# The modulation's columns made on VectorE beside the gates and the networks' first part, instead of on GpSimd

## Chip, cores and metric

One core of a Trainium2 chip runs the program. The metric is the device time of one execution in microseconds (us); less is better.

## The reference

Two transformer blocks follow each other on 512 tokens of width 1024, in float32. The first block has two layers, each with a gated pair of mixers (banded attention and a short convolution) and a gated network of width 2816. The second block has four attention mixers and a convolved network; its norms and residuals are scaled and shifted by a modulation that depends on a condition vector `c` alone:

```python
# first block, each of two layers
h = rms_norm(x, g_pre_mix[l]); z = h @ w_in[l]
q, k, v, cb, cc, cx, ga, gb = jnp.split(z, splits, axis=-1)
y_attn = band_attention(q, k, v, attn_sink[l]) @ w_attn_proj[l]
y_conv = (cb * short_conv(cc * cx, conv_w[l])) @ w_conv_proj[l]
mix = (sigmoid(ga) * y_attn + sigmoid(gb) * y_conv) @ w_out[l]
x = x + rms_norm(mix, g_post_mix[l])
f = (silu(h @ w_gate[l]) * (h @ w_up[l])) @ w_down[l]      # h = rms_norm(x, g_pre_ffn[l])
x = x + rms_norm(f, g_post_ffn[l])
# second block
mod = silu(c) @ ada_w + ada_b          # (1, 1024) @ (1024, 6144): 48 columns of 128
sh_a, sc_a, gt_a, sh_m, sc_m, gt_m = jnp.split(mod, 6, axis=-1)
h = rmsnorm(x, norm_mix_g) * (1.0 + sc_a) + sh_a
```

The product `silu(c) @ ada_w` is called the modulation. It needs nothing of the first block, so its 48 columns of 128 numbers can be made at any time while the first block runs.

## The kernel before

**Tiles.** Everything is kept transposed: 1024 features lie on 128 partitions in eight groups, 512 tokens along the free dimension. All large weights are cut into tiles of 1024x128 numbers (512 KB). SyncE (SP) loads them in the order of a list, `STREAM`, into a ring of `RING` = 5 slots, the tile `WR`. `load(place)` first waits until the tile five places earlier is used up, and SP's queue is in order, so a load that waits holds up the loads behind it.

**A tile's way.** ScalarE (ACT) rounds a tile to `WH` (`split_hi`, L747), VectorE (DVE) puts the rest `WR - WH` into the slot itself (`split_lo`, L1187), and TensorE (PE) makes three matmuls for each of the tile's eight groups of 128 features (L364 to L366), 24 in all, into one of two banks that take turns. `split_hi` and `split_lo` of a tile stand two tiles ahead (`AHEAD`) in the programs of ACT and DVE. Every engine runs its own program in the order in which it is written, with semaphores between them. In each program a function `chunk` runs over the eight groups of a tile; `late()` takes the next entry of a list of postponed work at groups 2, 4 and 6, and `done` is what the engine does with the bank when the tile is finished.

**Stages of a layer.** `qkv`; the convolution (tiles cc, cx, cb for each of eight pairs) with the banded attention woven in; the gates (ga, gb, ya, yc for each of eight j); the mixers' output (`out`, 8 tiles); the network's first part `ffn` (gate and up for each of 22 j); `down` (24 tiles). In `ffn`, for one j: when gate is done DVE multiplies its bank into CV (`ffn_gate`, L1441), ACT applies silu (L890), GpSimd (POOL) multiplies by RX (L1898); when up is done DVE multiplies (`ffn_up`, L1447), ACT rounds (`cut_f`, L894), DVE subtracts (L1453). ACT's order for one j is: round the next gate's weights, round the next up's weights, silu, `cut_f`. At the end of `out` and of `down`, `mean_of_out` (L501, L503) takes the mean of squares in the bank `misc`, which the modulation uses too.

**The modulation.** Weight tiles ("ada", idx) stand in the same list and ring: in each layer one behind each convolution pair, one behind each `out` tile, one behind each `down` column. POOL multiplies the tile by `CS` = silu(c) and adds the eight groups up in four instructions (L1874, L1877, L1879, L1883) into `MP`, 128x128 (`modulation`). PE multiplies `MP` by a column of ones (`modulate`, L429; a float32 matmul is recorded twice) and DVE copies the column from the bank into `MOD` (`modulated`, L1276). POOL's own order is: in the convolution, multiply by RX (L1888), then the modulation; in `out` and `down`, the modulation, then a sum of squares (L1864).

Of the kernel before, what the change touches and what calls it, by code (L numbers as in the profile page):

```python
# [11 lines left out]
P = 128  # L12
# [11 lines left out]
LATE_AT = 2, 4, 6  # L24
EPS = 1e-6
# [6 lines left out]
STREAM = []  # L32
for _l in range(LAYERS):
    STREAM += [("k", _l, t) for t in range(2)] + [("v", _l, t) for t in range(2)] + [("q", _l, j) for j in range(KT)]
    for _j in range(KT):
        STREAM += [("cc", _l, _j), ("cx", _l, _j), ("cb", _l, _j), ("ada", _l * 24 + _j)]
    for _j in range(KT):
        STREAM += [("ga", _l, _j), ("gb", _l, _j), ("ya", _l, _j), ("yc", _l, _j)]
    for _j in range(KT):
        STREAM += [("out", _l, _j), ("ada", _l * 24 + KT + _j)]  # L40
    for _j in range(FT):
        STREAM += [("gate", _l, _j), ("up", _l, _j)]
    for _j in range(KT):
        STREAM += [("down", _l, _j, k) for k in range(3)] + [("ada", _l * 24 + 2 * KT + _j)]
for _m in range(3):
    STREAM += [("z", 4 * _m + j) for j in range(4)] + [("v2", 2 * _m + j) for j in range(2)]
STREAM += [("z", 12 + j) for j in range(4)] + [("kvc",), ("v2", 6), ("fg",)]
STREAM += [("phi", j) for j in range(4)]
STREAM += [("mixed", j) for j in range(KT)]
for _j in range(FT):  # L50
    STREAM += [("gate2", _j), ("val2", _j)]
for _j in range(KT):
    STREAM += [("down2", _j, k) for k in range(3)]
NCH = len(STREAM) + 1
PLACE = {name: i for i, name in enumerate(STREAM)}
GEMM = [name for name in STREAM if name[0] != "ada"]
# [272 lines left out]
def tensor_program(e, m, c):  # L329
# [101 lines left out]
    def convolution(l, i):  # L431
        for pair in (2 * i, 2 * i + 1):
# [3 lines left out]
            later(lambda pair=pair: modulate(l * 24 + pair))  # L436
# [68 lines left out]
    def out_of_mixers(l):  # L505
        for o in range(KT):
            whole(chunk(("out", l, o), m.MH, m.ML,
                        ready=(lambda k: e.wait_ge(*c.at("mix", l, k))) if o == 0 else None))
            later(lambda o=o: modulate(l * 24 + KT + o))
        late()  # L510
        mean_of_out(2 * l)

    def ffn(l):
# [4 lines left out]
        for j in range(2, FT):  # L518
            whole(chunk(("gate", l, j), m.HH, m.HL))
            whole(chunk(("up", l, j), m.HH, m.HL))  # L520

    def down(l):
        for o in range(KT):
# [6 lines left out]
            later(lambda o=o: modulate(l * 24 + 2 * KT + o))  # L530
        late()
# [638 lines left out]
def vector_program(e, m, c):  # L1170
# [19 lines left out]
    def chunk(name, done=None, nk=KT, split_at=0):  # L1190
# [82 lines left out]

    def modulated(idx):
# [34 lines left out]
    def after_conv(l, pair):  # L1309
        modulated(l * 24 + pair)  # L1310
        cut_u(l, pair)

    def convolution(l, i):
        for pair in (2 * i, 2 * i + 1):
# [3 lines left out]
            later(lambda pair=pair: after_conv(l, pair))  # L1318
# [81 lines left out]
    def gates(l):  # L1400
        for j in range(KT):
            whole(chunk(("ga", l, j), lambda: gate_in(l, j, 0, "ga", l, j)))
# [28 lines left out]
    def out_of_mixers(l):  # L1431
        for o in range(KT):
            whole(chunk(("out", l, o), lambda: copy_out(2 * l, o, "out", l, o)))
            later(lambda o=o: modulated(l * 24 + KT + o))
        late()
# [19 lines left out]
    def ffn(l):  # L1455
# [11 lines left out]
        for j in range(2, FT):  # L1467
            whole(chunk(("gate", l, j), lambda: ffn_gate(l, j)))
            whole(chunk(("up", l, j), lambda: ffn_up(l, j)))

    def down(l):
        for o in range(KT):
# [3 lines left out]
            later(lambda o=o: modulated(l * 24 + 2 * KT + o))  # L1476
        late()
# [33 lines left out]
    e.wait_ge(*c.at("misc_free", "mod", 47))  # L1511
# [334 lines left out]
def pool_program(e, m, c):  # L1846
# [20 lines left out]
    def modulation(idx):  # L1867

        place = PLACE["ada", idx]
        w = m.WR[:, place % RING, :, :]  # L1870
        e.wait_ge(*c.at("landed", place))
        if idx == 0:
            e.wait_ge(*c.at("cond"))
        e.tensor_tensor(w, w, m.CS[:, :].unsqueeze(2).to_broadcast([P, KT, P]), ALU.mult).then_inc(  # L1874
            *c.up("ada", ("ada_product", idx)))
# [299 lines left out]
```

## Time and profile before

| what | us |
|---|---|
| median of 3 runs (2908.06 to 2910.29) | 2908.93 |
| the profiled execution | 2907.51 |
| its span | 2905.7 |
| PE busy in it | 2675.1 (92%) |
| DVE / ACT / POOL busy | 1395.3 / 915.5 / 385.2 |

| stage (of the profiled span) | first layer | second layer |
|---|---|---|
| qkv | 94.3 | 94.2 |
| convolution and attention | 265.2 | 265.5 |
| gates | 174.9 | |
| out | 56.4 | 53.9 |
| ffn | 256.9 | 258.8 |
| down | 121.5 | |

The profile is one execution; its span is 1.8 us below that execution's device time. PE is busy in 92% of it, but matmuls overlap in the records, so what a stage costs is read from its length and from the waits in it. The stages' borders are where the last matmul of a stage's last tile ends.

### The profile page before, as it was taken

What the parts mean: (1) busy time and instruction counts of PE and PEld (TensorE: products, weight loads), DVE (VectorE), ACT (ScalarE), POOL (GpSimd) and SP (SyncE); (2) the same over time, 40 slices, a digit from 0 to 9 for tenths busy, and PEclk for the clock granted to TensorE, in tenths of its full rate; (3) what the DMA queues carried; (4) which work ended last, traced back from release to release, by engine and by line L of the source; (5) the groups of instructions that cost most, each with busy time, mean ns of one, the idle gap of its engine ahead of it and who ended that gap; (6) DMA issues with size and microseconds to landing.
All of it is one profiled execution on the core that took longest, in us unless ns stands there. A gap on an engine that the chain in (4) does not pass through costs nothing.

```text
span 2905.7 us, 29433 instructions
## 1 busy us (share of the span) xinstructions
PE 2675.1 (92%) x11163; PEld 2075.5 (71%) x11163; DVE 1395.3 (48%) x2442; ACT 915.5 (32%) x1521; POOL 385.2 (13%) x304
## 2 busy tenths in 40 slices
PE   8888899989999898989998999989977777899999
PEld 6666688768888676667876888867764444688887
DVE  5666644354433566664434444344334656455532
ACT  3233322242222323333223222234333434333321
POOL 0012200511124102110024111430000000100000
PEclk9999999999999999999999999999976676999999
DMA  4212233423334221122333332333210000123332
GB/s 138 66 58 66 71 97 95 130 83 98 95 109 138 87 73 59 59 73 89 100 110 101 95 101 94 131 116 113 85 58 1 0 1 0 58 88 101 95 113 91
DMA packets 67210, 242.16 MB, mean 83 GB/s; under 512 B 7510, under 2 KB 7766, under 8 KB 67072
## 3 DMA queue, kind: packets, MB, share of 16 engines
q1 hardware_dynamic: 65088, 234.44, 25.1%
q0 software_dynamic: 832, 3.75, 0.4%
q8 instruction: 91, 1.49, 0.2%
q10 hardware_dynamic: 1152, 2.10, 0.2%
q14 instruction: 47, 0.39, 0.0%
HBM read 238.12 MB, written 2.13 MB: 83 GB/s over the span
## 4 chain that ended last, share of the span: by engine, by line
PE 83%; DVE 10%; ACT 2%; issue 2%; DMA 2%; POOL 1%; POOLq 0%; SPq 0%; DVEq 0%; ACTq 0%
PE bank L364 23%; PE bank L365 23%; PE bank L366 23%; PE bank L461 3%; PE bank L473 2%; DMA WR<-in_weights 2%; PE bank L452 2%; PE bank L675 1%; PE bank L381 1%; DVE WL L1187 1%; PE bank L646 1%; PE bank L632 1%; ACT WH L747 1%; DVE TG L1356 1%; PE bank L640 1%
## 5 line engine op out<-in xcount | busy, mean ns | idle before, releaser
L364 PE MATMUL bank<-HH,WH 128*128 128x512 f32 x2088 | 908.8, 435 | 32.1 <-DVE HL L1211 24.4
L366 PE MATMUL bank<-HH,WL 128*128 128x512 f32 x2088 | 821.3, 393 | 0.0
L365 PE MATMUL bank<-HL,WH 128*128 128x512 f32 x2088 | 821.2, 393 | 0.0
L1187 DVE TENSOR_TENSOR WL<-WR,WH 128x1024 fp32r<-128x1024 f32 x393 | 490.9, 1249 | 488.9 <-ACT WH L747 488.3
L747 ACT ACTIVATE WH<-WR 128x1024 fp32r<-128x1024 f32 x393 | 414.5, 1055 | 758.4 <-PE bank L366 657.3
L364 PEld LDWEIGHTS bank<-HH,WH 128*128 128x128 f32 x2088 | 396.5, 190 | 139.8 <-issue 54.6
L365 PEld LDWEIGHTS bank<-HL,WH 128*128 128x128 f32 x2088 | 397.0, 190 | 100.9 <-issue 18.4
L366 PEld LDWEIGHTS bank<-HH,WL 128*128 128x128 f32 x2088 | 396.0, 190 | 84.9
L364 PE MATMUL bank<-FH,WH 128*128 128x512 f32 x528 | 206.6, 391 | 0.0
L366 PE MATMUL bank<-FH,WL 128*128 128x512 f32 x528 | 205.7, 390 | 0.0
L365 PE MATMUL bank<-FL,WH 128*128 128x512 f32 x528 | 205.5, 389 | 0.0
L1874 POOL TENSOR_TENSOR WR<-WR,CS 128x1024 f32<-128x1024 f32 x48 | 91.1, 1899 | 346.7 <-DMA WR<-in_weights 346.7
L1898 POOL TENSOR_TENSOR CV<-CV,RX 128x512 f32<-128x512 f32 x44 | 78.3, 1779 | 431.4 <-ACT CV L890 431.4
L366 PEld LDWEIGHTS bank<-FH,WL 128*128 128x128 f32 x528 | 99.1, 188 | 20.8
L364 PEld LDWEIGHTS bank<-FH,WH 128*128 128x128 f32 x528 | 99.2, 188 | 20.3
L365 PEld LDWEIGHTS bank<-FL,WH 128*128 128x128 f32 x528 | 99.2, 188 | 19.9
L461 PE MATMUL bank<-KT,QS 128*128 128x256 f32 (+1 forms) x256 | 96.5, 466 | 16.9 <-DVE ST L1338 16.7
L473 PE MATMUL bank<-SCR,VZ 128*128 128x256 f32 (+1 forms) x256 | 91.0, 442 | 22.4 <-DVE SCR L1322 22.4
L1888 POOL TENSOR_TENSOR CV<-CV,RX 128x512 f32<-128x512 f32 x16 | 27.6, 1728 | 624.5 <-DVE CV L1296 624.5
L675 PE MATMUL bank<-SCR,VS 128*128 128x512 f32 (+3 forms) x160 | 74.0, 558 | 22.4 <-DVE SCR L1322 14.5
L1447 DVE TENSOR_TENSOR CV<-CV,bank 128x512 f32<-128x512 f32 x44 | 30.3, 688 | 122.7 <-PE bank L366 122.5
L894 ACT ACTIVATE FH<-CV 128x512 fp32r<-128x512 f32 x44 | 27.8, 632 | 189.9 <-DVE CV L1447 189.9
(296 smaller groups left out, 3246.3 us busy)
## 6 DMA issues: line engine op xcount, KB each, us to landing
WR<-in_weights SPq DMA_DIRECT2D x441, 512.0 KB, 3.5
xT<-in_x SPq DMA_DIRECT2D x8, 256.0 KB, 6.8
out_x<-xT ACTq DMA_DIRECT2D x8, 256.0 KB, 3.8
WINN<-bias_vectors POOLq DMA_DIRECT2D x1, 1824.0 KB, 7.6
WIND<-bias_vectors POOLq DMA_DIRECT2D x1, 1024.0 KB, 11.7
AUX<-in_aux SPq DMA_DIRECT2D x1, 768.0 KB, 9.1
AUX<-in_aux POOLq DMA_DIRECT2D x1, 384.5 KB, 3.5
WIND<-bias_vectors POOLq DMA_DIRECT2D x1, 256.0 KB, 11.6
```

Source lines behind the costliest of these rows:

```text
L364: e.matmul(bank, hi, hi_x[:, k0 + k, :], start=first and k == 0, stop=False)
L365: e.matmul(bank, hi, lo_x[:, k0 + k, :], start=False, stop=False)
L366: mm = e.matmul(bank, lo, hi_x[:, k0 + k, :], start=False, stop=last and k == nk - 1)
L452: tr = e.transpose(bank[:, at:at + P], src, m.ident)
L461: e.matmul(m.sb[q % 2][:, 0:w], m.QS[:, a, P * q:P * q + P], m.KK[:, t, k0:k0 + w], start=True, stop=True).then_inc(*c.up("scored", ("scor ...
L473: e.matmul(m.ob[:, BAND_START[k]:BAND_START[k] + w], m.VZ[:, 2 * t + a, k, :], m.PT[:, BAND_OFF[k]:BAND_OFF[k] + w], start=a == 0 and k == ...
L675: e.matmul(m.ob[:, P * k:S], m.VS[:, a, k, :], m.PT[:, CAUSAL_POFF[k]:CAUSAL_POFF[k] + w], start=n == 0 and k == 0 and kind != "nsa", stop ...
L747: e.activation(m.WH[:, n % SPLIT, :, :], m.WR[:, place % RING, :, :], ACT.Copy).then_inc(*c.up("split_hi", ("hi", n)))
L1187: e.tensor_tensor(m.WL[:, r, :, :], m.WR[:, r, :, :], m.WH[:, s, :, :].bitcast(F32), ALU.subtract).then_inc(*c.up("split_lo", ("lo", n)))
L1447: e.tensor_tensor(sil, sil, bank_of("up", l, j), ALU.mult).then_inc(*c.up("f_in", ("f_in", l, j), ("acc_free", "up", l, j)))
L1874: e.tensor_tensor(w, w, m.CS[:, :].unsqueeze(2).to_broadcast([P, KT, P]), ALU.mult).then_inc(*c.up("ada", ("ada_product", idx)))
L1898: e.tensor_tensor(sil, sil, m.RX, ALU.mult).then_inc(*c.up("silu_normed", ("silu", l, j)))
```

## The change

The modulation's columns leave POOL. DVE makes one in eight instructions: a multiplication by a column of `CS` (TENSOR_SCALAR), then seven times multiply and add (SCALAR_TENSOR_TENSOR), each 128x128 and each waiting for the one ahead of it. It does so at group 4 (`COLUMN_AT`) of the tiles ga (j of 1 to 7), of the first `out` tile, and of the `ffn` tiles gate 2 to 17, behind that tile's `split_lo`. PE's product and DVE's copy come at group 4 of the tile behind. The loads move too: a modulation tile is loaded behind each yc tile, and behind the up tiles 1 to 16; convolution, `out` and `down` have none any more. `RING` stays 5. The array of weights in memory keeps its order (`TILES`).

```diff
+COLUMN_AT = 4
-STREAM = []
+TILES = []                       # as STREAM before, the order in memory
+ADA_FFN = 2 * KT
+def load_order():
+    out, l = [], 0
+    for name in TILES:
+        if name[0] == "ada":
+            continue
+        out.append(name)
+        if name[0] == "yc":
+            out.append(("ada", 24 * name[1] + name[2]))
+        elif name[0] == "up" and 1 <= name[2] <= ADA_FFN:
+            out.append(("ada", 24 * name[1] + KT + name[2] - 1))
+    return out
+STREAM = load_order()
 # tensor_program
-            later(lambda pair=pair: modulate(l * 24 + pair))                 # convolution
             whole(chunk(("ga", l, j), m.HH, m.HL))
+            if j:
+                later(lambda: None, lambda j=j: modulate(l * 24 + j - 1))
             whole(chunk(("gb", l, j), m.HH, m.HL))
-            later(lambda o=o: modulate(l * 24 + KT + o))                     # out
-        late()
+            if o == 0:
+                later(lambda: None, lambda: modulate(l * 24 + KT - 1))
         mean_of_out(2 * l)
             whole(chunk(("gate", l, j), m.HH, m.HL))
+            if j <= ADA_FFN + 1:
+                later(lambda: None, lambda j=j: modulate(l * 24 + KT + j - 2))
             whole(chunk(("up", l, j), m.HH, m.HL))
-            later(lambda o=o: modulate(l * 24 + 2 * KT + o))                 # down
-        late()
         mean_of_out(2 * l + 1)
 # vector_program
+            if k == COLUMN_AT and column is not None:
+                modulation(column)
+    def modulation(idx):
+        place = PLACE["ada", idx]
+        w = m.WR[:, place % RING, :, :]
+        e.wait_ge(*c.at("landed", place))
+        if ADA_BEFORE[idx] is not None:
+            e.wait_ge(*c.at("misc_free", "mod", ADA_BEFORE[idx]))
+        else:
+            e.wait_ge(*c.at("cond"))
+        e.tensor_scalar(m.MP[:, :], w[:, 0, :], m.CS[:, 0:1], None, ALU.mult).then_inc(*c.up("ada", ("ada_part", idx, 0)))
+        for k in range(1, KT):
+            e.wait_ge(*c.at("ada_part", idx, k - 1))
+            e.scalar_tensor_tensor(m.MP[:, :], w[:, k, :], m.CS[:, k:k + 1], m.MP[:, :], ALU.mult, ALU.add).then_inc(
+                *c.up("ada", ("ada_part", idx, k), *([("ada_sum", idx)] if k == KT - 1 else [])))
-            whole(chunk(("gate", l, j), lambda: ffn_gate(l, j)))
+            whole(chunk(("gate", l, j), lambda: ffn_gate(l, j),
+                        column=l * 24 + KT + j - 2 if j <= ADA_FFN + 1 else None))
+            if j <= ADA_FFN + 1:
+                later(lambda: None, lambda j=j: modulated(l * 24 + KT + j - 2))
 # pool_program: modulation() and its calls are gone
-        e.tensor_tensor(w, w, m.CS[:, :].unsqueeze(2).to_broadcast([P, KT, P]), ALU.mult)
 # sync_program
-        e.dma_start(m.WR[:, r, :, :], m.d["weights"][place])
+        e.dma_start(m.WR[:, r, :, :], m.d["weights"][TILE[name]])
```

On DVE, in the middle of `ffn`, two j stood so before (WL is `split_lo`, CV<-bank `ffn_gate`, CV<-CV,bank `ffn_up`, FL its rest):

```order
L1187 TENSOR_TENSOR WL<-WR,WH 128x1024
L1441 TENSOR_TENSOR CV<-bank,RX 128x512
L1187 TENSOR_TENSOR WL<-WR,WH 128x1024
L1447 TENSOR_TENSOR CV<-CV,bank 128x512
L1453 TENSOR_TENSOR FL<-CV,FH 128x512
L1187 TENSOR_TENSOR WL<-WR,WH 128x1024
L1441 TENSOR_TENSOR CV<-bank,RX 128x512
```

The same place of the changed program, where MP is the column being made and MOD the finished one:

```order
L1211 TENSOR_TENSOR WL<-WR,WH 128x1024
L1309 TENSOR_SCALAR MP<-WR,CS 128x128
L1312 SCALAR_TENSOR_TENSOR MP<-WR,CS,MP 128x128 x7
L1480 TENSOR_TENSOR CV<-bank,RX 128x512
L1211 TENSOR_TENSOR WL<-WR,WH 128x1024
L1317 COPY MOD<-bank 128x1
L1486 TENSOR_TENSOR CV<-CV,bank 128x512
L1492 TENSOR_TENSOR FL<-CV,FH 128x512
L1211 TENSOR_TENSOR WL<-WR,WH 128x1024
```

The eight instructions of a column now stand between the splitting of the next gate's weights and the reading of this gate's bank. On POOL, the convolution and the start of `out` stood so before (two of eight pairs):

```order
L1888 TENSOR_TENSOR CV<-CV,RX 128x512
L1874 TENSOR_TENSOR WR<-WR,CS 128x1024
L1877 TENSOR_TENSOR WR<-WR 128x512
L1879 TENSOR_TENSOR WR<-WR 128x256
L1883 TENSOR_TENSOR MP<-WR 128x128
L1888 TENSOR_TENSOR CV<-CV,RX 128x512
```

The whole first layer on POOL in the changed program:

```order
L1910 TENSOR_TENSOR CV<-CV,RX 128x512 x8
L1895 MEMSET QS 128x512
L1904 TENSOR_TENSOR QS<-QS,SCR 128x512 x7
L1918 TENSOR_TENSOR CV<-CV,RX 128x512 x22
L1895 MEMSET QS 128x512
```

POOL keeps the multiplications by RX and the sums of squares, and nothing of the modulation.

## Rows read from the trace of the kernel before

**Rows 1.** Windows: stretch, length, busy PE, PEld, DVE, ACT, POOL, granted clock, DMA.

```profile
94.30:359.50 265.20, 235.35 (x1009) 177.09 (x1008) 172.40 (x394) 89.37 (x215) 48.18 (x40) 0.96 0.19 62
534.40:590.80 56.40, 48.33 (x207) 37.98 (x205) 19.04 (x25) 14.09 (x17) 39.55 (x35) 0.97 0.44 140
1503.80:1557.70 53.90, 46.69 (x206) 36.76 (x204) 18.24 (x25) 14.15 (x18) 38.20 (x33) 1.00 0.47 147
590.80:847.70 256.90, 250.62 (x1080) 203.40 (x1080) 115.03 (x134) 83.51 (x109) 41.35 (x25) 0.99 0.29 92
```

**Rows 2.** Timeline of POOL, DVE and ACT in ffn, first layer: start, length, instruction.

```profile
702.58 1.82 POOL L1898 TENSOR_TENSOR CV<-CV,RX 128x512 f32<-128x512 f32 x1 [9.06 <-ACT CV L890]
...
706.31 0.69 DVE L1447 TENSOR_TENSOR CV<-CV,bank 128x512 f32<-128x512 f32 x1 [3.06 <-PE bank L366]
707.09 0.63 ACT L894 ACTIVATE FH<-CV 128x512 fp32r<-128x512 f32 x1 [4.58 <-DVE CV L1447]
707.63 1.05 ACT L747 ACTIVATE WH<-WR 128x1024 fp32r<-128x1024 f32 x1
708.71 1.23 DVE L1187 TENSOR_TENSOR WL<-WR,WH 128x1024 fp32r<-128x1024 f32 x1 [0.26 <-ACT WH L747]
...
711.81 1.06 ACT L747 ACTIVATE WH<-WR 128x1024 fp32r<-128x1024 f32 x1 [3.13 <-PE bank L366]
712.78 0.61 ACT L890 ACTIVATE CV<-CV 128x512 f32<-128x512 f32 x1
713.46 1.82 POOL L1898 TENSOR_TENSOR CV<-CV,RX 128x512 f32<-128x512 f32 x1 [9.06 <-ACT CV L890]
```

**Rows 3.** Chain that ended last, one turn in out: start, length, what.

```profile
547.76 4.62 DMA WR<-in_weights
...
552.40 1.07 ACT WH L747
...
554.93 0.46 POOL MP L1883
```

**Rows 4.** Timeline of DVE and POOL in the convolution's first and second pair.

```profile
104.64 1.28 DVE L1356 TENSOR_SCALAR SCR<-SCR,ST 128x256 f32<-128x256 f32 x4
...
119.33 3.96 DVE L1356 TENSOR_SCALAR TG<-TG,ST 128x256 f32<-128x256 f32 x3
123.21 0.55 DVE L1356 TENSOR_SCALAR CV<-CV,ST 128x256 f32<-128x256 f32 x1
...
119.02 1.90 POOL L1874 TENSOR_TENSOR WR<-WR,CS 128x1024 f32<-128x1024 f32 x1
```

**Rows 5.** Timeline of PE behind them, with the idle time ahead and its releaser.

```profile
122.53 0.44 PE L452 MATMUL bank<-CO,TG 128*128 128x128 f32 x2 [2.35 <-DVE TG L1356]
...
125.83 1.19 PE L461 MATMUL bank<-KT,QS 128*128 128x256 f32 x2 [2.16 <-DVE ST L1338]
```

**Rows 6.** Windows of PE from one such wait to the next: length, busy, granted clock, DMA.

```profile
125.83:191.13 65.30, 57.99 (x252) 0.97 0.20 65
191.13:257.80 66.67, 59.84 (x253) 0.94 0.20 64
```

**Rows 7.** Chain that ended last, end of out in the first layer.

```profile
590.86 0.61 ACT SCR L871
...
592.37 1.13 PE bank L501 x2
593.49 0.87 PE bank L503 x2
```

**Rows 8.** DVE groups by line and form; MP's matmuls; the page's DMA issues.

```profile
L1704 DVE TENSOR_SCALAR TT<-TT,ST 128x128 f32<-128x128 f32 x2 | 0.6, 280 | 0.0
L1706 DVE SCALAR_TENSOR_TENSOR SCR<-CV,ST,SCR 128x128 f32<-128x128 f32 x2 | 0.7, 351 | 0.1
...
L429 PE MATMUL bank<-ONEB,MP x96: 164/246/250, 134.8 to 1937.8; 128*128 128x1 f32 x96
...
WR<-in_weights SPq DMA_DIRECT2D x441, 512.0 KB, 3.5
```

More of the change, by code:

```diff
@@ L37 @@
     for _j in range(KT):
-        STREAM += [("ga", _l, _j), ("gb", _l, _j), ("ya", _l, _j), ("yc", _l, _j)]
+        TILES += [("ga", _l, _j), ("gb", _l, _j), ("ya", _l, _j), ("yc", _l, _j)]
     for _j in range(KT):
-        STREAM += [("out", _l, _j), ("ada", _l * 24 + KT + _j)]
+        TILES += [("out", _l, _j), ("ada", _l * 24 + KT + _j)]
     for _j in range(FT):
-        STREAM += [("gate", _l, _j), ("up", _l, _j)]
+        TILES += [("gate", _l, _j), ("up", _l, _j)]
     for _j in range(KT):
-        STREAM += [("down", _l, _j, k) for k in range(3)] + [("ada", _l * 24 + 2 * KT + _j)]
+        TILES += [("down", _l, _j, k) for k in range(3)] + [("ada", _l * 24 + 2 * KT + _j)]
@@ L45 @@
 for _m in range(3):
[L46 to L49, printed above, removed]
+    TILES += [("z", 4 * _m + j) for j in range(4)] + [("v2", 2 * _m + j) for j in range(2)]
+TILES += [("z", 12 + j) for j in range(4)] + [("kvc",), ("v2", 6), ("fg",)]
+TILES += [("phi", j) for j in range(4)]
+TILES += [("mixed", j) for j in range(KT)]
@@ L50 @@
 for _j in range(FT):
-    STREAM += [("gate2", _j), ("val2", _j)]
+    TILES += [("gate2", _j), ("val2", _j)]
 for _j in range(KT):
-    STREAM += [("down2", _j, k) for k in range(3)]
-NCH = len(STREAM) + 1
+    TILES += [("down2", _j, k) for k in range(3)]
+NCH = len(TILES) + 1
+TILE = {name: i for i, name in enumerate(TILES)}
+ADA_FFN = 2 * KT
[10 more added lines that the diff above has]
+    return out
@@ L55 @@
+STREAM = load_order()
 PLACE = {name: i for i, name in enumerate(STREAM)}
+_ADA = [name[1] for name in STREAM if name[0] == "ada"]
+ADA_BEFORE = {idx: _ADA[i - 1] if i else None for i, idx in enumerate(_ADA)}
 GEMM = [name for name in STREAM if name[0] != "ada"]
@@ L1188, in split_lo, with chunk @@
             *c.up("split_lo", ("lo", n)))
-    def chunk(name, done=None, nk=KT, split_at=0):
+    def chunk(name, done=None, nk=KT, split_at=0, column=None):
         for k in range(nk):
@@ L1432, in out_of_mixers @@
         for o in range(KT):
-            whole(chunk(("out", l, o), lambda: copy_out(2 * l, o, "out", l, o)))
-            later(lambda o=o: modulated(l * 24 + KT + o))
-        late()
+            whole(chunk(("out", l, o), lambda: copy_out(2 * l, o, "out", l, o), column=None if o else l * 24 + KT - 1))
+            if o == 0:
+                later(lambda: None, lambda: modulated(l * 24 + KT - 1))
         add_out(2 * l, N["gate", l, 0], lambda k: m.small("g_post_mix", l * KT + k),
@@ L1900, in pool_program @@
         for o in range(KT):
-            modulation(l * 24 + 2 * KT + o)
             if o < KT - 1:
@@ L1921, in pool_program @@
         add_square_of_out(4, o)
-_ADA = [name[1] for name in STREAM if name[0] == "ada"]
-ADA_BEFORE = {idx: _ADA[i - 1] if i else None for i, idx in enumerate(_ADA)}
 def sync_program(e, m, c):
@@ L1937, in load @@
                 e.wait_ge(*c.at("done", N[before]))
-        e.dma_start(m.WR[:, r, :, :], m.d["weights"][place]).then_inc(*c.up(f"landed{r}", ("landed", place), by=16))
+        e.dma_start(m.WR[:, r, :, :], m.d["weights"][TILE[name]]).then_inc(*c.up(f"landed{r}", ("landed", place), by=16))
     e.dma_start(m.SM[:, :], m.d["small"]).then_inc(*c.up("ld_small", ("loaded", "small"), by=16))
```

35 lines of the change are left out of this document (7 added, 28 removed).

## The prediction, made before the changed kernel ran

> **What bounds the kernel now.** I read the windows by stage first [rows 1]. The reader should compare a stage's length with its matmuls. In ffn the same POOL instruction returns after 713.46 - 702.58 = 10.88 us [rows 2], and PE makes one gate tile and one up tile in that time, so a tile of 24 matmuls costs 5.44 us. Forty-four tiles are 239.4 of ffn's 256.9 us; the rest is its start. ffn is bound by PE and nothing waits long there. Eight out tiles are 43.5 us, but the two out stages last 56.4 and 53.9 us: something else bounds them. The convolution has 265.2 us for 24 tiles and the attention; PE waits in it for DVE, 2.35 and 2.16 us in one turn of two pairs [rows 5], and the granted clock is below full, 0.96 of 2.4 GHz on average [rows 1].
>
> Next I read the chain that ended last, in out. A turn goes from one load of weights to POOL's last addition into MP, which frees a slot: 547.76 to 554.93 and 0.46 us more [rows 3], 7.6 us in place of 5.44. It is a ring: the slot of a modulation tile, the load into it, ACT's rounding, DVE, POOL, the slot again. The question for the change is whether it opens this ring, and whether it closes one elsewhere.
>
> **What the change removes.** *The ring in out.* Without modulation tiles each load waits for a tile of matmuls used five places earlier. The stages come to 8 x 5.44 us and one PE product of 0.25 us [rows 8], 43.8 us: 12.6 and 10.1, together **-22.7**. What could be late next is ACT's square of the bank (0.61 us [rows 7]) and DVE's copy of it, which have the 5.44 us until the bank's next turn, so nothing.
>
> *The end of out and down.* ACT starts on the last tile's bank at 590.86, but the mean's first matmul only starts at 592.37, behind DVE's copies of the bank and of the last column, because it shares the modulation's bank; the second follows at 593.49 [rows 7]. Without a column there the first starts with ACT's square (0.61 us, shorter than the matmul's 1.13), and the second right behind it: 592.37 - 590.86 = 1.51 us, at four places (two layers, out and down): **-6.0**.
>
> *POOL beside DVE in the convolution.* Four DVE multiplications take 1.28 us while POOL is idle, and 3.96 + 0.55 = 4.51 us while POOL multiplies modulation tiles [rows 4]; each first one starts and ends with POOL's instructions. POOL's multiplication by RX ahead of it stays. The 3.2 us less arrive at PE, because both its waits there are for this chain of DVE [rows 5]; the first wait (2.35) goes, the second (2.16) shrinks to about 1.3. This happens in one turn of two pairs, eight times in two layers: **-25.8**.
>
> *The clock behind it.* Two turns with the same work differ: 66.67 us at a mean granted clock of 0.94, 65.30 at 0.97 [rows 6]. The clock took (0.06 x 66.67) - (0.03 x 65.30) = 2.0 us more from the one, which became 1.37 us longer: two thirds of clock time lost is time lost. Over a layer's convolution 0.04 x 265.2 = 10.6 us are lost [rows 1], so 7.1 us on the path. It fell to the lower level of 1.2 GHz after such waits of over 2 us. In the second out stage PE's waits of about 1 us (46.69 busy of 53.90) left it at 1.00 [rows 1]. With the shorter waits that stay I take it as not falling: **-14.2**, with 0 and -21.2 as bounds.
>
> *PE's products.* There are 48 before and after, each about 0.25 us of PE [rows 8]. Of before, 32 lay on PE-bound stretches (convolution, down), of after 14 in the gates; those in out and in ffn are counted with their rings. 18 x 0.25: **-4.5**.
>
> **What it adds.** *A column on DVE* is one multiplication of 280 ns and seven of 351 ns, both of this very shape [rows 8]. Each waits for the one ahead; I add 0.03 us per hand-over (a transfer that ended at 552.38 released ACT at 552.40 [rows 3]). 0.28 + 7 x 0.351 + 7 x 0.03 = 2.95 us. Bounds: 2.45 if all eight cost 280 and hand-overs are kept near 0.03, 3.2 with 0.06 per hand-over.
>
> The Trainium skill (VectorE: DVE Perf Modes, section "The TRN2 errata") has a row of 58 cycles plus one per element from SBUF to SBUF, and itself says that it is too low. By it 128 elements take 194 ns, a column some 1.8 us, and the time about 2884 us by the sum below. The row of 351 ns decides.
>
> *In the gates* a column costs nothing. In the tile ga DVE has four instructions of 0.69 us and an ACT rounding of 0.63 left from the tile before, then a split of 1.23 [rows 2] and the column: it ends about 7.4 us after the tile began, and reads ga's bank 2 us late. That bank is needed at 10.9. PE's product stands at 5.44 + 2.72 = 8.2, 0.8 us behind the column. If that cover were gone, each microsecond would cost 14.
>
> *In ffn* this is the place that decides. There the list is now modulation tile, gate, up, modulation tile, and so on. Five places behind the modulation tile of j stands the up tile of j+1. So its load waits until the column of j is done. What waits for that load: ACT rounds its weights ahead of silu of j, in order. silu feeds POOL, POOL feeds ffn_up, that feeds cut_f, and ACT rounds the gate weights of j+2 only behind cut_f. DVE splits these weights, and the next column stands behind that split. This is a closed ring, and PE is not in it. Its length from rows 2 and 8:
> - column's end to SP 0.03, load 3.5, to ACT 0.03;
> - ACT rounds, to silu: 712.78 - 711.81 = 0.97; to POOL: 713.46 - 712.78 = 0.68; POOL 1.82, to DVE 0.05;
> - ffn_up to cut_f: 707.09 - 706.31 = 0.78; to ACT's rounding 0.54; to DVE's split 1.08; split 1.23; column 2.95.
>
> Together 13.66 us against 10.88. PE then stands at group 4 of each up tile until the column is there; by 3.1 us after a column it ends the up tile, by 11.2 it stands at the next product, so it waits some 2.4 us. The first column ends 3.5 + 0.06 + 1.08 + 1.23 + 2.95 = 8.8 us after gate 2 began, fifteen turns follow, and 3.1 us remain of up 17: 8.8 + 15 x 13.66 + 3.1 = 216.8 us, against 16 x 10.88 = 174.1. That is 42.7 us in a layer, **+85.4** in two. From gate 18 on there is no column and PE sets the pace again. If the clock falls in these waits, PE's own 11.2 us grow into the 2.4 us of waiting first, so that I charge nothing. Bounds of the turn: 13.2 with the short column, 14.8 with a load that takes 4.62 as in rows 3 (there another one was under way; here the one issued just ahead is that of a gate, landed by then).
>
> **The sum.** -22.7 - 6.0 - 25.8 - 14.2 - 4.5 + 85.4 = +12.2 us. The profiled execution took 2907.51, which gives 2919.7; the median is 1.4 above it, so **2921 us**.
>
> **Rivals.**
> - *The ring in ffn closes but is short enough (the other side).* The total is zero at a turn of about 13.3 us and 5.8 us lower at 13.1. A column of 2.45 us gives 13.16 and 2905, no change that a measurement tells; at 2.35 or below it is faster. For it: the hand-overs in one engine are estimated. Against it: the 351 ns are of the same operation and form.
> - *A column far shorter still:* if each dependent instruction started while the one ahead drains, so that eight took 1.8 us, the turn is 12.5 us and the time 2884. Against it: the same 351 ns. The errata row of the Trainium skill's page named above would give such a column.
> - *The ring does not hold PE at all:* the loads come early enough and ffn keeps 10.88 us. Then only 32 products of 0.25 are added: -73.2 + 8, about 2843. For it: the load has two tiles' time in the list. Against it: every step above stands in an engine's order, and out shows such a ring working.
> - *The convolution's clock stays low:* the DVE time is saved but the level falls as before: 2935.
> - *The load is the slow one of two:* a turn of 14.8 us, 18 us more a layer: 2957.
>
> **How the numbers follow.** Forecast case (turn 13.4 to 14.0, clock regained) 46%; low clock 15%; slow load 6%; short column 20%, of which two thirds come out within 0.2%; a column of 1.8 us 5%; no ring 8%. Runs of this kernel lie within about 0.1% of each other, so 0.2% (5.8 us) is what can be told from no change. Slower: 0.63; same: 0.17; faster: 0.20. The range leaves out the slow load above and, below, no ring and the column of 1.8 us, 2 in 10: 2895 to 2945. The likeliest case alone gives 2912 to 2930.
>
> **What the profile will show.** Right: in ffn the gates' DVE reading returns every 13.7 us for gates 2 to 17 and every 10.9 from 18; PE waits about 2.4 us at the product with MP, and SP's loads wait for DVE's column; ffn lasts about 300 us, out about 44, each convolution about 243; the four DVE multiplications take 1.3 us in every pair; the mean's first matmul starts with ACT's last square. Wrong: a turn near 11 us in ffn, or a column under 2.4 us; waits of over 2 us left in the convolution, or its clock still at 0.96; PE waiting at the product in the gates.

## The result, and the profile after

The changed kernel took 2930.57, 2932.84 and 2939.88 us, the kernel before 2908.49 (median of four) beside it: a ratio of 1.0088, 95% interval [1.0067, 1.011]. It is slower, as forecast, and inside the range, but by about 26 us and not by 12. A fourth execution, of 3421.78 us at a granted clock of 0.73 in place of 0.95, is left out of this and of the table of the loads, though it stands in the median of 2936.36 us from which the expectations below start. The profiled execution is the shortest, 2930.57 us with a span of 2928.7.

The stages, taken as ahead (from last matmul to last matmul), account for its 23.0 us over the span before:

| stage | before, two layers | after | difference | forecast |
|---|---|---|---|---|
| convolution | 265.2 + 265.5 | 244.2 + 244.3 | -42.2 | -44.0 |
| gates | 174.9 + 174.9 | 175.9 + 175.9 | +2.0 | +3.5 |
| out | 56.4 + 53.9 | 47.3 + 47.2 | -15.8 | -22.7 |
| ffn: from up 1 to up 17 | 174.1 + 174.1 | 223.1 + 223.6 | +98.5 | +85.4 |
| ffn: the rest | 82.8 + 84.7 | 81.9 + 81.3 | -4.3 | -3.0 |
| down | 121.5 + 121.5 | 119.7 + 119.7 | -3.6 | -4.0 |
| qkv | 94.3 + 94.2 | 95.5 + 92.1 | -0.9 | -1.5 |
| second block, up to its mixers | 220.9 | 216.5 | -4.4 | -1.5 |
| its mixers and `mixed` | 373.4 | 367.1 | -6.3 | 0 |

The last column holds the forecast's own terms: the 32 products of 0.25 us that leave the convolution and down stand in those rows, and the ends of out and down (4 x 1.51) in the starts of the stages behind them.

The windows of the changed kernel (stretch, length, busy time of PE, PEld, DVE, ACT, POOL, granted clock, DMA): the first convolution, both out stages, both ffn stages; then one turn in ffn in two pieces, and the end of the second out tile.

```profile
95.50:339.70 244.20, 225.40 (x995) 170.37 (x996) 158.96 (x387) 89.31 (x215) 14.28 (x9) 1.00 0.17 52
515.60:562.90 47.30, 45.68 (x196) 37.35 (x195) 21.66 (x27) 13.81 (x17) 9.15 (x7) 0.96 0.32 101
1500.00:1547.20 47.20, 45.58 (x195) 37.28 (x194) 21.66 (x27) 13.81 (x17) 9.15 (x7) 0.96 0.31 101
562.90:868.00 305.10, 270.21 (x1110) 213.50 (x1109) 157.09 (x278) 83.92 (x109) 39.23 (x23) 0.95 0.31 104
1547.20:1852.10 304.90, 272.52 (x1109) 215.42 (x1109) 157.07 (x277) 83.83 (x109) 39.24 (x23) 0.94 0.31 104
...
694.73:701.25 6.52, 6.52 (x16) 5.19 (x17) 1.71 (x3) 1.58 (x2) 0.68 (x1) 0.50 0.49 163
701.25:709.30 8.05, 7.90 (x35) 6.20 (x33) 5.32 (x13) 1.69 (x2) 1.12 (x1) 1.00 0.18 66
...
525.42:530.25 4.83, 4.83 (x16) 3.89 (x17) 1.65 (x3) 0.39 (x1) 0.00 (x0) 0.68 0.65 221
```

Against [rows 1] the reader should see three things. The convolution is 21 us shorter at a clock of 1.00 instead of 0.96. ffn is 48 us longer, with DVE's busy time 42 us higher and POOL's about as it was (39.2 us, 41.4 before). Its clock, 0.99 before, is 0.95, because in about every second turn PE falls to the lower level (0.50 of 2.4 GHz) behind its wait. The stretch from 694.73 to 701.25 is one of the longest of these falls; most last about half as long.

The chain that ended last in the changed kernel shows one whole turn of the ring in ffn (start, length, what):

```profile
709.31 3.86 DMA WR<-in_weights
...
713.20 1.06 ACT WH L771
714.26 0.53 ACT CV L914
...
714.86 1.82 POOL CV L1918
...
716.77 0.70 DVE CV L1486
...
717.55 0.04 ACT FH L918
...
718.09 1.05 ACT WH L771
...
719.16 0.04 DVE WL L1211
719.20 1.11 issue
720.31 0.29 DVE MP L1309
...
723.32 4.19 DMA WR<-in_weights
```

A load of up weights is followed by ACT's rounding, silu, POOL, ffn_up on DVE, cut_f on ACT, the rounding of the next gate weights, their split, the eight instructions of the column, and at 723.32 by the next up load. PE does not occur in this turn: 14.01 us against the 10.88 of [rows 2]. In 27 of the 30 turns of the two layers, the time of the turn less its up load is 10.15 us, to within 0.02: the load, which varies from 3.4 to 4.3 us, sets the length of the turn one for one. The waits in ffn of the first layer say the same (who waits for whom: sum, times, longest), first PE's, then SP's:

```profile
PE bank L452 <- DVE MP L1312: 29.8, 16, 2.9
...
SPq L1953 <- DVE MP L1312: 153.4, 16, 10.6
```

PE waits at the product with MP in all 16 tiles, 1.9 us on average; SP's queue waits for the column 16 times, 9.6 us on average.

In out, the chain of the changed kernel shows why its stages are 3.5 us above 43.8:

```profile
519.12 1.07 ACT WH L771
...
520.22 0.03 DVE WL L1211
...
521.36 0.29 DVE MP L1309
...
522.06 1.28 DVE MP L1312
...
525.42 0.35 PE bank L452 x2
```

The one column left there stands behind a split that waits for ACT (a table load of 1.28 us and a rounding ahead of it), one of its instructions takes 1.28 us in place of 0.36, and PE waits 1.6 us for it; then the clock falls, 0.68 in the stretch behind it (windows above).

### The profile page after: what moved, and what is told of

It is laid out like the page before. It is cut to its first block, busy times and chain, and to the rows that moved or that the text cites. A ratio compares the mean times of both kernels' runs of the same rounds, so it can differ in the third digit from the quotient of the medians.

```text
span 2928.7 us, 29625 instructions
## 1 busy us (share of the span) xinstructions
PE 2680.8 (92%) x11163; PEld 2076.8 (71%) x11163; DVE 1491.9 (51%) x2826; ACT 917.0 (31%) x1521; POOL 158.8 (5%) x112
## 4 chain that ended last, share of the span: by engine, by line
PE 74%; DVE 13%; ACT 4%; issue 4%; DMA 3%; POOL 1%; POOLq 0%; SPq 0%; DVEq 0%; ACTq 0%
PE bank L387 20%; PE bank L389 20%; PE bank L388 20%; DMA WR<-in_weights 3%; DVE MP L1312 3%; PE bank L483 2%; ACT WH L771 2%; PE bank L495 2%; PE bank L474 2%; PE bank L699 1%; POOL CV L1918 1%; PE bank L404 1%; DVE WL L1211 1%; PE bank L670 1%; PE bank L656 1%
## 5 line engine op out<-in xcount | busy, mean ns | idle before, releaser
L387 PE MATMUL bank<-HH,WH 128*128 128x512 f32 x2088 | 919.4, 440 | 32.0 <-DVE HL L1237 24.3
L1211 DVE TENSOR_TENSOR WL<-WR,WH 128x1024 fp32r<-128x1024 f32 x393 | 489.0, 1245 | 555.4 <-ACT WH L771 555.2
L1312 DVE SCALAR_TENSOR_TENSOR MP<-WR,CS,MP 128x128 f32<-128x128 f32 x336 | 120.1, 358 | 11.9
L1918 POOL TENSOR_TENSOR CV<-CV,RX 128x512 f32<-128x512 f32 x44 | 77.5, 1762 | 535.6 <-ACT CV L914 535.6
L483 PE MATMUL bank<-KT,QS 128*128 128x256 f32 (+1 forms) x256 | 89.7, 437 | 13.5 <-DVE ST L1375 13.3
L699 PE MATMUL bank<-SCR,VS 128*128 128x512 f32 (+3 forms) x160 | 72.8, 550 | 22.7 <-DVE SCR L1359 14.9
L1904 POOL TENSOR_TENSOR QS<-QS,SCR 128x512 f32<-128x512 f32 x36 | 46.7, 1297 | 662.7 <-ACT SCR L895 627.2
L840 ACT ACTIVATE SCR<-bank 128x256 f32<-128x256 f32 (+1 forms) x104 | 46.5, 447 | 103.9 <-PE bank L474 103.8
L495 PEld LDWEIGHTS bank<-SCR,VZ 128*128 128x128 f32 x256 | 47.0, 188 | 41.6 <-DVE SCR L1359 29.4
```

Source lines behind the costliest of these rows:

```text
L387: e.matmul(bank, hi, hi_x[:, k0 + k, :], start=first and k == 0, stop=False)
L483: e.matmul(m.sb[q % 2][:, 0:w], m.QS[:, a, P * q:P * q + P], m.KK[:, t, k0:k0 + w], start=True, stop=True).then_inc(*c.up("scored", ("scor ...
L495: e.matmul(m.ob[:, BAND_START[k]:BAND_START[k] + w], m.VZ[:, 2 * t + a, k, :], m.PT[:, BAND_OFF[k]:BAND_OFF[k] + w], start=a == 0 and k == ...
L699: e.matmul(m.ob[:, P * k:S], m.VS[:, a, k, :], m.PT[:, CAUSAL_POFF[k]:CAUSAL_POFF[k] + w], start=n == 0 and k == 0 and kind != "nsa", stop ...
L1211: e.tensor_tensor(m.WL[:, r, :, :], m.WR[:, r, :, :], m.WH[:, s, :, :].bitcast(F32), ALU.subtract).then_inc(*c.up("split_lo", ("lo", n)))
L1312: e.scalar_tensor_tensor(m.MP[:, :], w[:, k, :], m.CS[:, k:k + 1], m.MP[:, :], ALU.mult, ALU.add).then_inc(*c.up("ada", ("ada_part", idx, ...
```

## Experiments

Ratios are to the kernel before on the same chip, with 95% intervals. "Turn" is the mean time from the end of one column to that of the next in ffn, 15 in each layer; "up load" is the mean from issue to landing of the loads up 4 to up 17, 28 in two layers. Runs told of with one chip number were made one after the other on one chip. A run is named by the first part of its label.

**e5: the kernel before, with short work on POOL in the convolution.**

```diff
+        if short:                      # convolution only
+            e.tensor_tensor(w[:, 0:1, :], w[:, 0:1, :], CS[:, 0:1]..., ALU.mult)
+            e.tensor_tensor(m.MP[:, :], w[:, 0, :], w[:, 1, :], ALU.add)
+            return
```

> The kernel before, with POOL's four instructions for a column in the convolution replaced by two of 128x128 (six of eight groups of 16 columns' sums are left out there); loads, products, copies and waits stay in the convolution. Theory (DVE's four multiplications were 3.2 us longer beside POOL's long instructions, PE waited for them, and the clock fell behind these waits): the convolution falls from 265.3 us to about 247 in each layer, its four multiplications take 1.3 us in every pair, no stretch at the lower clock is left in it, and the time is 2908.5 - 2 x 18.5 = 2871 us (2862 to 2882). Rival (the convolution's gain of the change came from the 512 KB loads and the products that left it, not from POOL's instructions): the convolution stays at 260 us or more and the time above 2897.

Measured: 2869.5 us, 0.9859 [0.9845, 0.9874]. Both convolutions last 246.0 us. The window of the first:

```profile
94.20:340.30 246.10, 227.56 (x1012) 171.99 (x1011) 160.20 (x395) 89.33 (x215) 20.99 (x25) 1.00 0.20 67
```

The 48 multiplications into TG on DVE, all of the run (count, then least, median and most in ns, first and last start):

```profile
L1356 DVE TENSOR_SCALAR TG<-TG,ST x48: 352/409/620, 119.2 to 1279.7; 128x384 f32<-128x384 f32 x32, 128x256 f32<-128x256 f32 x16
```

The most is 620 ns, where [rows 4] show four multiplications of 4.51 us in all; the clock is 1.00. The loads and products are still there, so they are not the cause: POOL's long instructions are. The changed kernel's 244.2 us lack the eight products of 0.25 besides.

**e12: the best version below (e6), with a delay on DVE in the convolution.**

```diff
             e.wait_ge(*c.at("rec", hd))
+            if h == 1:                 # one head in each turn of two pairs
+                for x in range(10):    # each waits for the one ahead
+                    e.tensor_scalar(m.MP[:, :], m.ident, m.const("qmask", 1, 0), None, ALU.mult)
             for q in range(QT):
```

> The kernel with the column first (e6, 2836 us), with ten multiplications of 128x128 on DVE, each waiting for the one ahead (10 x 0.32 = 3.2 us), ahead of the four multiplications that once lay beside POOL, in every turn of two pairs of the convolution. No POOL work and no load comes back. Theory (PE waits for this chain of DVE, and the clock falls behind the longer waits): PE waits of about 2.3 us come back, with them stretches at the lower clock, each convolution grows from 244.3 to some 263 us (12.8 of waits and 7 of the clock), and the time is 2836 + 38 = 2874 us (2866 to 2882). Rival A (the clock did not fall because of these waits): the clock stays at 1.00, a convolution grows by 12.8, and the time is 2862 (2857 to 2865). Rival B (PE waited for something else beside POOL): under 2850.

Measured: 2877.9 us, 0.9903 [0.988, 0.9925]; each convolution 264.8 us. The window of the first:

```profile
94.50:359.30 264.80, 235.62 (x996) 176.96 (x996) 170.48 (x427) 89.34 (x215) 14.28 (x9) 0.95 0.15 48
```

PE's wait that came back in it (sum, times, longest):

```profile
PE bank L474 <- DVE TG L1399: 11.9, 4, 3.0
```

Time on DVE alone, with no modulation on POOL, brings back the length of the kernel before and its clock. In e6 the convolution has no such wait, and 6.5 us in its other wait for DVE where there are 5.0 here: the waits grow by 10.4 us, the stage by 20.5. I put the other 10.1 us down to the clock, 0.05 x 264.8 = 13.2 us of clock time: three quarters of it, where I took two thirds. Theory confirmed; both rivals fail by over 12 us.

**e2: half a column in ffn and out.**

```diff
-        for k in range(1, KT):
+        n = KT // 2 if idx % 24 >= KT else KT
+        for k in range(1, n):
```

> The changed kernel with only four of the eight instructions of a column in ffn and in out (half of the modulation's sum is left out there); loads, products and copies stay. Ring theory: every microsecond of DVE's column is a microsecond of the turn, four instructions at 0.385 us are 1.54, so the turn falls from 14.1 to 12.6 us, ffn from 305 to 281, out by some 1.5 us, and the time to 2936 - 50 = 2886 us (2878 to 2896). Rival (the turn is set by the late loads and the lower clock, and the column lies partly beside them): less than half of that comes off, the turn stays above 13.3 us and the time above 2910.

Measured: 2886.07 us, 0.9918 [0.99, 0.9937], turn 12.39. The turn is 1.7 us shorter for 1.54 us less on DVE: the column lies in the ring with its whole length.

**e1: the modulation tiles loaded one j later, so that their slot is free when the up load wants it.**

```diff
-        elif name[0] == "up" and 1 <= name[2] <= ADA_FFN:
-            out.append(("ada", 24 * name[1] + KT + name[2] - 1))
+        elif name[0] == "up" and 2 <= name[2] <= ADA_FFN + 1:
+            out.append(("ada", 24 * name[1] + KT + name[2] - 2))
```

> The changed kernel with the network's modulation tiles loaded behind the up tiles 2 to 17 instead of 1 to 16; columns, products and copies stay at the same tiles and in the same number. The column is then made one pair of tiles earlier after its load than in the changed kernel, and the up load five places behind it no longer has to wait for it. Theory (a ring of slot, up load, ACT, silu, POOL, ffn_up, cut_f, rounding, split, column sets the turn of 14.1 us): the ring opens, the turn of a j is PE's own 10.88 us and a product of 0.25, ffn lasts 261 us instead of 305, the whole 2936 - 2 x 16 x 2.97 = 2841 us (2832 to 2852), and PE no longer waits at the product with MP. Rival (DVE with eight more instructions for each j, or their traffic on the memory ports, is too slow whatever the slots do): the turn stays above 13 us and the time above 2920.

Measured: 2881.03 us, 0.99 [0.9883, 0.9917], ffn 277.1 and 276.5 us. Neither expectation holds: the ring opened, but the turn came to 12.3 us (median; 12.36 in the mean), not 11.13. The chain of this run:

```profile
698.31 3.56 DMA WR<-in_weights
...
701.89 1.07 ACT WH L771
...
704.12 0.29 DVE MP L1309
...
707.27 0.35 PE bank L452 x2
...
710.27 0.24 PE bank L389
...
710.52 3.69 DMA WR<-in_weights
```

This is a second ring, which I had overlooked, and PE is in it: with three slots for a j, the gate load of j+2 waits until up j is done; then come rounding, split, column, product and the second half of the next up tile, 12.21 us.

**e9: e1, with product and copy one tile later.**

```diff
-                later(lambda: None, lambda j=j: modulate(l * 24 + KT + j - 2))
+                later(*[lambda: None] * 3, lambda j=j: modulate(l * 24 + KT + j - 2))
```

(The copy on DVE likewise.)

> The kernel with the loads behind up 2 to 17 (e1), the column where e1 has it, and PE's product and DVE's copy one tile later (group 2 of the next gate tile) in ffn. Theory of the second ring (it runs through PE's product): with the product later the ring is cut although the column stays as late as it was, the turn is 11.1 us, ffn 261 us, the time 2881 - 32 = 2849 us (2841 to 2859). Rival (DVE's late reading of the gate's bank, or ACT's late silu behind it, holds the turn of e1): the turn stays above 12 us and the time above 2868.

Measured: 2848.43 us, 0.979 [0.9773, 0.9806]; up tiles end 11.14 us apart, ffn 260.1 and 259.6. The second ring did run through the product. Its out stages, unchanged, took 45.7 and 47.2.

**e6: e1, with the column ahead of the split.**

```diff
-COLUMN_AT = 4
+COLUMN_AT = 0
         for k in range(nk):
+            if k == COLUMN_AT and column is not None:
+                modulation(column)
             if k == split_at:
                 split_lo(N[name] + AHEAD)
             if k in LATE_AT:
                 late()
-            if k == COLUMN_AT and column is not None:
-                modulation(column)
```

> The kernel with the loads behind up 2 to 17 (e1), and DVE's column at group 0 ahead of split_lo instead of behind it. Theory (what is left of e1's turn of 12.3 us is a second ring: up tile done, load of the gate weights 3.6, ACT's rounding 1.09, split 1.23, column 2.95, product, the second half of the up tile 2.7, up tile done): the column no longer waits for the gate's load, it ends some 5 us after the up tile, PE finds it done at the product 8.2 us after it, the turn is 11.13 us and ffn 261 us; in out the column ends ahead of POOL's sum of squares and out lasts some 45 us instead of 47.2. Time 2881 - 32 - 4 = 2845 us (2837 to 2855). Rival (DVE is what is short: split and gate reading stand behind the column now): turn above 12 us, time above 2868.

Measured: 2836.04 us, 0.975 [0.9733, 0.9766]: the fastest version, ahead of both kernels. Windows of out and ffn in the first layer:

```profile
514.50:558.30 43.80, 43.80 (x195) 36.27 (x195) 21.12 (x27) 13.83 (x18) 9.70 (x7) 1.00 0.31 109
558.30:817.60 259.30, 254.21 (x1109) 206.32 (x1108) 155.69 (x277) 87.03 (x109) 35.08 (x23) 0.99 0.36 122
```

ffn's up tiles are 11.14 us apart, 10.88 and one product, and PE waits for MP nowhere. out lasts the 43.8 us that I had forecast for the changed kernel: there it was the place of the single column that cost 3.4 us a layer.

**e8: the changed kernel with the column ahead of the split (e6's edit alone).**

> The changed kernel with its own loads (behind up 1 to 16) and only DVE's column moved to group 0, ahead of split_lo. By the ring's terms the way from ffn_up's start to the column is then ffn_up 0.69, ACT's cut_f, DVE's rest of it, 2.15 us in all, in place of cut_f 1.34, ACT's rounding 1.08 and the split 1.23, 3.65 us: the turn falls by 1.5 from 14.1 to 12.6 us, ffn from 305 to 281, out by 2, and the time to 2936 - 48 - 4 = 2884 us (2875 to 2895). Rival (the place of the column does not matter, only the slot that it holds up): the turn stays at 13.7 to 14.1 and the time at 2920 or more.

Measured: 2868.16 us, 0.9858 [0.9843, 0.9873]. One turn of its chain:

```profile
699.92 3.47 DMA WR<-in_weights
...
703.42 1.06 ACT WH L771
...
706.99 0.70 DVE CV L1486
...
707.77 0.64 ACT FH L918
...
709.05 0.29 DVE MP L1309
...
712.07 3.40 DMA WR<-in_weights
```

The rounding and the split are gone from the ring, 12.15 us in this turn, and its loads are shorter too (up load 3.56), so that the time fell further than the 2875 to 2895 us that I expected: the turn is 12.24 in the mean where I had 12.6. out lasts 43.8 here as well. The rival, for which only the slot counted, fails.

**e3, e7, e14: smaller loads of the modulation tiles in ffn** (e3 half, e7 and e14 one eighth). All eight instructions of a column are kept, but they read the part that is loaded over and over (this line of the edit is left out here), so the rest of the sum is left out.

```diff
+        n = KT // 2 if name[0] == "ada" and name[1] % 24 >= KT else KT      # e7, e14: 1
-        e.dma_start(m.WR[:, r, :, :], m.d["weights"][TILE[name]])
+        e.dma_start(m.WR[:, r, 0:n, :], m.d["weights"][TILE[name]][:, 0:n, :])
```

> The changed kernel with half-sized loads (256 KB) of the modulation tiles in ffn and of out's one; the column still has eight instructions, which read the four groups that were loaded twice over (half of the modulation is left out). Theory A (the up load in the ring takes 3.8 to 4.3 us instead of 3.5 because the modulation tile's load is issued 0.37 us behind it and shares the DMA engines): with half of that traffic the up load comes back to about 3.5 to 3.6, the turn to 13.7 us and the time to some 2924 us (2915 to 2930). Theory B (the up load is slow for another reason, such as the place of the tile in memory or the load of the gate ahead): up loads stay at 3.8 and more, the turn at 14.1, and the time at 2931 to 2940.

> The changed kernel with loads of one eighth (64 KB) for the modulation tiles in ffn and of out's one; the column's eight instructions all read the one group that is loaded (seven eighths of these modulation sums are left out). Half the size took the up load from 3.85 to 3.72 us only. Theory A (the traffic issued 0.37 us behind it lengthens the up load in proportion): the up load comes to about 3.55 to 3.6, the turn to 13.7 us, ffn to 299, the time to 2936 - 2 x 15 x 0.3 = 2926 us (2920 to 2931). Theory B (the traffic explains only part): up loads stay at 3.7 and over, the turn at 13.9 or more, the time at 2931 to 2938.

**e11, e15: the changed kernel again; e16: e8 again**, to compare on one chip.

> The changed kernel as it is, beside the next one on one chip. Its up loads took 3.85 us where they were first run; in e8 the same order of issues, a whole modulation tile 0.37 us behind, gave 3.55, and there the loads behind yc, which nothing shares, were 3.47 and not 3.6. Theory A (the load's length goes with the place and time of the run, and the tile behind it matters little): up loads and turn come out here as in the next kernel within 0.1 us, and the time lies within 3 us of it; where the loads are 3.5 the turn is 13.7. Theory B (the whole tile behind it lengthens the up load in this kernel): up loads of 3.8 and more, a turn of 14.1, and 2936 us, some 9 us above the next kernel.

> The kernel with modulation loads of one eighth in ffn (e7) again, on the same chip as the changed kernel. Theory A: the up load within 0.1 us of the changed kernel's, the times within 3 us. Theory B: up load 3.5, turn 13.7, 2927 us, some 9 us below the changed kernel.

> The changed kernel once more, as the measure for the next two on the same chip. Its up loads took 3.85 us in both profiles so far (on one chip), its turn 14.1 us. If the place of the run makes the load long: 3.5 to 3.6 on another chip, a turn near 13.7 and some 2926 us. If the kernel's own order of loads does: 3.8 to 3.9 again, 14.1 us, 2931 to 2940 us.

> The kernel with the column ahead of the split (e8) once more. Its up loads took 3.55 us, with the same whole modulation tile 0.37 us behind each. If the place of the run decides: the same length as the changed kernel's beside it, within 0.1 us. If the kernel decides (the loads meet other work there): 3.5 to 3.6 whatever the changed kernel's are, and some 2868 us.

**e17: the changed kernel, its modulation loads held back until the up load has landed.**

```diff
+        if name[0] == "ada" and STREAM[place - 1][0] == "up":
+            e.wait_ge(*c.at("landed", place - 1))
```

> The changed kernel, but SP waits for the up load to land before it issues the modulation tile's load behind it, so that nothing is issued while the up load is under way, or hardly. All work is kept. Theory (a load issued just behind lengthens the load in the ring): up loads of 3.5 to 3.6, a turn of 13.7 to 13.8 us, ffn 299 to 301, and 2936 - 30 x 0.3 = 2927 us (2920 to 2932). Rival (the length has another cause): up loads within 0.1 us of the changed kernel's, and its time within 4 us.

Measured (the chip of the first comparison is not known):

| chip | kernel | up load, mean / median | turn, mean / median | time |
|---|---|---|---|---|
| | before, no load behind | 3.56 / 3.54 | | 2908.49 |
| | changed | 3.85 / 3.79 | 14.09 / 14.01 | 2932.84 (1.0088 [1.0067, 1.011]) |
| 1 | e11, changed again | 3.88 / 3.85 | 14.08 / 14.01 | 2936.62 (1.0093 [1.0078, 1.0108]) |
| 1 | e14, one eighth | 3.60 / 3.61 | 13.78 / 13.76 | 2928.72 (1.006 [1.0041, 1.0079]) |
| 2 | e3, one half | 3.71 / 3.71 | 13.90 / 13.86 | 2932.56 (1.0075 [1.0058, 1.0092]) |
| 3 | e7, one eighth | 3.52 / 3.48 | 13.69 / 13.66 | 2927.39 (1.0061 [1.0046, 1.0076]) |
| 3 | e8, whole | 3.56 / 3.51 | | 2868.16 |
| 4 | e15, changed | 3.63 / 3.54 | 13.78 / 13.69 | 2933.88 (one run) |
| 4 | e16, e8 again | 3.55 / 3.49 | | 2866.37 (one run) |
| 4 | e17, kept apart | 3.49 / 3.49 | 13.91 / 13.72 | 2930.58 (1.0072 [1.0055, 1.0089]) |

Against what was expected: e7 is as its theory A had it; e3 lies between its two theories in load and turn, with a time as theory B; e16's loads fit both of its cases.

On chip 1 the load behind matters: e11 against e14 differ by 0.28 us a load, 0.30 a turn and 7.9 us in time, as theory B had it (e14's five executions spread from 2921 to 2936 us, so the load and the turn say more than the time). On chip 4 the changed kernel has up loads of 3.63, within 0.1 of e16, as the place of the run would have it; but its time, one run, is that of the other theory. Keeping the loads apart (e17) takes off 0.14 us there; its turn of 13.91 is no shorter than e15's, and times 3.3 us apart, one of them of a single run, decide nothing between its two theories.

So both seem to have a share: the same kernel's load differs by 0.25 us between two places, and the neighbour adds 0.1 to 0.3. Whether it is the chip or the execution that differs, and why the neighbour weighs more in one place, is not settled. e17 gains little also because its gate loads, now issued 0.37 to 1.4 us behind the modulation tile's, take 4.45 us in place of 3.6, as this one in its chain, issued 1.2 us behind, which ACT waits for:

```profile
739.20 4.31 DMA WR<-in_weights
...
743.53 1.07 ACT WH L771
```

## Why the prediction was right, and where it was wrong

The direction and the rings were right, and the size was wrong by a factor of two. Two terms of the sum failed: "load 3.5" in ffn's ring, which measured 3.85 in the profile, and "the stages come to 8 x 5.44 us and one PE product" for out, whose stages took 47.3 us in place of 43.8.

**The ring in ffn** was described rightly, step by step: e2 shows the column in it one for one, e8 its rounding and split, e1 its slot. What was mis-sized is the term "load 3.5". I took it from the page's median [rows 8], of loads with nothing behind them, and it measured 3.85. The other steps together are as forecast: load, 0.03 of issue and 10.13 for the rest make 14.01 in the mean. The remaining 0.08 is mostly three turns in which the clock's fall is longest: PE then ends an up tile so late that the gate load which it releases lands 0.15 to 1.0 us behind cut_f. With 3.52 us of load, e7's turn has the forecast's 13.66 as its median. The truth lies between the forecast case and the rival with the slow load (4.62, turn 14.8). Fifteen turns in two layers at 14.09 in place of 13.66 are 12.9 of the 13.1 us by which ffn's turns came out above +85.4. This excess is not the same in every execution: in e15, with loads of 3.63, ffn's turns came to +93.0 in place of +98.5. Of the 7.6 us above the forecast the turns are 3.6 there, and the rest is mainly the last up tile, which met a stretch at the lower clock.

**The column's price** was right: TENSOR_SCALAR 0.28, the others 0.352, 0.385 from start to start, 2.98 us against 2.95. The short column of the second largest case and the 1.8 us estimated from a row of the Trainium skill (VectorE: DVE Perf Modes, section "The TRN2 errata") did not come about. The 336 multiply-and-adds and the 48 multiplications of the changed kernel (least, median and most in ns):

```profile
L1312 DVE SCALAR_TENSOR_TENSOR MP<-WR,CS,MP x336: 350/352/1270, 366.1 to 1804.9; 128x128 f32<-128x128 f32 x168
...
L1309 DVE TENSOR_SCALAR MP<-WR,CS x48: 278/280/284, 365.8 to 1802.2; 128x128 f32<-128x128 f32 x48
```

**PE's wait and the clock in ffn.** PE waits 1.9 us at the product, not 2.4, and the clock falls there, as I allowed for: up tiles end 12.3 and 15.5 us apart in turn. Charging nothing for it was right to within the 0.08 us above, since PE is not in this ring but for the three turns named there.

**The ring in out** opened, but 6.9 us of the -22.7 stayed away. The step that failed is "the stages come to 8 x 5.44 us and one PE product": I gave the column left there a place beside other work, without following what DVE and ACT have to do at that point. e6 and e8 give 43.8 with the same column ahead of the split.

**The convolution** gave 42.2 of 44.0 us, by the steps named: the multiplications into TG fell from at most 1740 ns to 416, PE's first wait is gone, the clock is back. e5 and e12 show it from both sides. The kernel before and the changed one:

```profile
L1356 DVE TENSOR_SCALAR TG<-TG,ST x48: 353/650/1740, 119.3 to 1316.9; 128x384 f32<-128x384 f32 x32, 128x256 f32<-128x256 f32 x16
...
L1393 DVE TENSOR_SCALAR TG<-TG,ST x48: 352/413/416, 120.5 to 1312.1; 128x384 f32<-128x384 f32 x32, 128x256 f32<-128x256 f32 x16
```

**The end of out and down.** The mean's first matmul starts 0.20 us ahead of ACT's last square, where it was 1.51 us behind it [rows 7]:

```profile
562.75 1.02 PE L525 MATMUL bank<-QS,CO 128*128 128x512 f32 x2
562.95 0.60 ACT L895 ACTIVATE SCR<-bank 128x512 f32<-128x512 f32 x1 [3.90 <-PE bank L389]
```

The starts of the stages behind gained 10.8 us at the four places (4.3 in ffn, 2.1 in qkv, 4.4 in the second block) where I had 6.0. That the rest is this step too was not tested.

**The gates** cost 2.0 us, not 3.5. PE does not wait there.

**The sum.** Ring in ffn +13.1 and out +6.9 above the forecast; convolution, gates and down +0.7 together; ends -4.8; the first qkv +1.2 and the second block's mixers -6.3, which no step of mine touches: +10.8, from +12.2 to the 23.0 of the profile. The mixers are chance, and here they were luck: in the profiles of the kernels here they took from 367 to 380 us with the same work in them, and in three of the changed kernel 367.1, 369.3 and 373.9. With the 373.4 us of before, the profile would show +29.3. The profiled execution is the least of its kernel; the others lie 2 to 9 us above it, while those of the kernel before beside them lie within 2.5 us of each other. Loads of changing length now set the pace, which would do that; it was not shown, and in another set (beside e1) the kernel before spread over 8 us itself.

## What to carry to other kernels

When a slot in a ring of buffers is given back by an engine's own work and not by the matmuls, follow the loop from slot to load to every in-order engine and back to the slot, and price the load with a range: here the same 512 KB took 3.5 to 3.9 us in the mean, by place and neighbour, and the median of undisturbed loads was the low end. The place of added work in an engine's program can matter more than its length: the changed kernel is 26 us slower than the one before, and e6, which has the same instructions and differs in the place of the loads and of the column, 73 us faster. After one ring is opened look for the next shorter one (e1) before expecting the full gain. Where the work of two engines collides, as DVE's multiplications with POOL's here, taking it off one can pay twice, once in the wait and once in the clock behind it.

## What was not expected of the hardware

- A load of 512 KB issued 0.37 us behind another takes 4.35 (e8) to 4.76 us (changed kernel) to land in the mean, and the one ahead of it 3.5 to 3.9; the share of the neighbour and of the chip differ as in the table.
- One of the column's 128x128 instructions took 1.28 us in place of 0.36 while POOL made a sum of squares of 1.39 us, and ended 0.16 us behind it (first out tile of the changed kernel). The Trainium skill (SBUF — State Buffer, section "SBUF: two separate sides") says that VectorE and GpSimd share one pair of ports as an exclusive lock, held for a whole instruction; the trace agrees.
- The ring's step "POOL 1.82" holds time beside DVE too. In 38 of 44 cases a split of DVE (L1211) has 0.66 us left when POOL's multiplication starts, and POOL takes 1.81 us; in four it has 0.39 left, and POOL takes 1.54; in the two where no split runs POOL takes 1.29. So it is longer by all but 0.14 us of what the split has left, and half a microsecond of the ring is of this kind, in the kernel before as well (least, median and most in ns):

```profile
L1918 POOL TENSOR_TENSOR CV<-CV,RX x44: 1292/1809/1817, 595.3 to 1848.4; 128x512 f32<-128x512 f32 x44
```

- The clock fell behind a wait of 1.6 us in one out stage and not behind the same wait in another: the stage took 47.2 us at a mean granted clock of 0.96 (changed kernel) or 45.6 at 1.00 (e9's first). A fall there costs about 1.5 us.
